# First channel tile's first two turns run inside the attention projection, and the last weight quarter split one step sooner

## Chip, cores and metric

One Trainium2 chip, all 8 cores, each running the same program on its own 256 of the 2048 tokens (a core shifts the sequence so that its own tokens stand last and fills the front with zero tokens). The cores exchange nothing. The metric is the device time in microseconds of the slowest core; below, "us" is microseconds.

## What is computed

One hybrid decoder block. What matters here is its beginning: the normed input times one wide weight matrix, of which some columns are the attention branch's values, keys and queries and others the convolved channels of the other branch.

```python
h = rms_norm(x, norm_w)                       # x: 2048 x 1024
proj = h @ w_in
(qkv_a, z_a, a_in, b_in, q_b, k_b, v_b, z_b, gate_a, gate_b) = jnp.split(proj, IN_SPLIT_IDX, axis=-1)
qkv_a = silu(causal_depthwise_conv(qkv_a, conv_w))      # 4 taps, per channel
q_b = rms_norm(q_b.reshape(B, T, DA_HEADS, 2, DA_QK_DIM), q_norm_w)
k_b = rms_norm(k_b.reshape(B, T, DA_HEADS, 2, DA_QK_DIM), k_norm_w)
...                                           # delta rule, differential attention, gates, output
```

## The kernel before

The program is a sequence of blocks, one per phase; at the end of a block all engines meet at a barrier, and every engine's instruction order within a block is written out by hand. Engines wait for each other by counters (semaphores). All products of the projections run as three matmuls per 128-row slice (`split3`): each float32 operand is split into a high part and the remainder, "hi" and "lo".

`phase_attn_proj` is the first block. Its turns `n` run over 34 token tiles: 16 of values (V), 16 of keys (K), 2 of queries (Q: n = 32 and 33). A K or Q turn is 24 matmuls of 128x512 on TensorE, then:

- ScalarE squares the result from PSUM (L411), VectorE sums and scales it (L480, L482), GpSimd takes the power -1/2 (L345), VectorE multiplies (L486, "normed", counter `s_kn`).
- TensorE transposes the normed tile (L505). It does this one turn late: `transpose(n-1)` stands behind the matmuls of turn n, and the last one, `transpose(33)`, stands alone at the block's end.
- ScalarE and VectorE write hi and lo of the transposed tile (L367, L433), also one turn late, and SyncE stores both to HBM (L332, k_s or q_s).

The weights of K and of Q come in four quarters through the staging tile `w_stage`. ScalarE writes a quarter's hi (L359) and VectorE its lo (L426). Three quarters are split at the start of the turn before the new kind begins (n = 31 for Q). The last quarter is split at the start of the new kind's first turn (n = 32), since its place is still read until turn 31's matmuls end.

When all of Q's quarters are split, SyncE loads the first two channel tiles' weights into `w_stage` (L321, 512 KB each). In SyncE's order this stands behind the stores of the last K tile (n = 31) and so behind that tile's lo.

`phase_chan_proj` is the second block. Its turns u project 128 channels over 512 tokens each (24 matmuls of 128x512); four turns make one channel tile with one weight tile, which ScalarE splits (L697) and VectorE finishes (L757). Each turn goes through ScalarE (first tap, L704), VectorE (three taps, L768), ScalarE (SiLU, L712), and two turns later a transposition on TensorE. TensorE may be up to three turns ahead of the taps. ScalarE starts the taps only when all stores of the first block have landed. SyncE opens the block with two stores of 1 MB each (L653, own_s) and then the third channel tile's weights (L649).

The end of the first block on TensorE, in the code before:

```python
                if n - 1 in order:
                    transpose(n - 1)
            ...
            transpose(len(tiles) - 1)
```

Of the kernel before, what the change touches and what calls it, by code (L numbers as in the profile page):

```python
# [15 lines left out]
F32 = mybir.dt.float32  # L16
F32R = mybir.dt.float32r
# [196 lines left out]
def phase_attn_proj(nc, k, ins, h_hi, h_lo, w_in, q_s, k_s, v_s):  # L214
# [21 lines left out]
    with ExitStack() as ctx:  # L236
# [14 lines left out]
        v_out = sb("v_out", [P, 2, WIDTH])  # L251
        ps = ctx.enter_context(nc.psum_tensor("ap_ps", [P, RING, NB], F32))
        psT = ctx.enter_context(nc.psum_tensor("ap_psT", [P, 2, NB], F32))
# [20 lines left out]
        def splits_at(n):  # L274


            all_but_last, last = range(PIECES - 1), range(PIECES - 1, PIECES)
            if n == 0:
                return [(tiles[0][0], range(PIECES))]
            return [(c, last) for c, f in first_of.items() if f == n] + [(c, all_but_last) for c, f in first_of.items() if f == n + 1]  # L280

# [68 lines left out]
        def _(act):  # L350
# [25 lines left out]
            def x_hi(t):  # L376
                for b in range(TB):
# [5 lines left out]
                    last.then_inc(s_xhi, 1)  # L383

            x_square(0)
            x_square(1)
            act.wait_ge(const.s_norm, 16)
            x_hi(0)
            for n, (cat, t) in enumerate(tiles):
                for of, pieces in splits_at(n):  # L390
                    split_w(of, pieces)
                if n == TT:
                    act.wait_ge(const.s_query, 1)
                if n == 0:
                    x_square(2)
                if cat == V_ and t + 1 < TT:
                    x_hi(t + 1)
                if cat == V_ and t + 3 < TT:
                    x_square(t + 3)
                act.wait_ge(s_mm, n + 1)  # L400
                if cat == V_:
                    if n >= 2:
                        act.wait_ge(s_vst[n % 2], n // 2 * 16)
                    bank = ps[:, n % 2 * 2, :]
                    nc.scalar.activation(k.ab[:, t, :], bank[:, 0:LOGITS], ACT.Copy)
                    nc.scalar.activation(v_out[:, n % 2, 0:VH - LOGITS], bank[:, LOGITS:VH], ACT.Copy).then_inc(s_va, 1)
                else:
                    m = order[n]
                    if m >= 2:
                        act.wait_ge(s_ss, m - 1)  # L410
                    nc.scalar.activation(sq[:, m % 2], ps[:, n % RING, :], ACT.Square).then_inc(s_sq, 1)  # L411
                if n - 1 in order:
                    hi(n - 1)
                if n == DECAY_TILE:
                    decay.scalar(act)
                if n == DECAY_TILE + 3:
                    decay.scalar_sums(act)
# [3 lines left out]
        def _(dve):  # L421
# [22 lines left out]
            def x_lo(t):  # L444
                for b in range(TB):
# [13 lines left out]
            for n, (cat, t) in enumerate(tiles):  # L459
                for of, pieces in splits_at(n):  # L460
                    split_w(of, pieces)
                if n == 0:
                    x_mean(2)
                if cat == V_ and t + 1 < TT:
                    x_lo(t + 1)
                if cat == V_ and t + 2 < TT:
                    x_scale(t + 2)
                if cat == V_ and t + 3 < TT:
                    x_mean(t + 3)
                if cat == V_:  # L470
                    dve.wait_ge(s_mm, n + 1)
                    if n >= 2:
                        dve.wait_ge(s_vst[n % 2], n // 2 * 16)
                    nc.vector.tensor_copy(v_out[:, n % 2, VH - LOGITS:WIDTH], ps[:, n % 2 * 2 + 1, 0:VH]).then_inc(s_vb, 1)
                else:
                    m = order[n]
                    dve.wait_ge(s_sq, m + 1)
                    if m >= 2:
                        dve.wait_ge(s_rs, m - 1)
                    nc.vector.tensor_reduce(ss[:, m % 2], heads(sq[:, m % 2]), AX_X, ALU.add).then_inc(s_ss, 1)  # L480
                    dve.wait_ge(s_ss, m + 1)
                    nc.vector.tensor_scalar(ss[:, m % 2], ss[:, m % 2], 1.0 / QK, EPS, ALU.mult, ALU.add).then_inc(s_ms, 1)  # L482
                    dve.wait_ge(s_rs, m + 1)
                    if m >= 2:
                        dve.wait_ge(s_tr, m - 1)
                    nc.vector.tensor_tensor(heads(kn[:, m % 2]), heads(ps[:, n % RING, :]),  # L486
                                            rs[:, m % 2, :, None].to_broadcast([P, 2 * HEADS, QK]), ALU.mult).then_inc(s_kn, 1)
                if n - 1 in order:
                    lo(n - 1)
                if n == TT // 2:  # L490
                    const.vector(dve)
                if n == DECAY_TILE:
                    dve.wait_ge(s_va, TT)
                    decay.vector(dve)
# [3 lines left out]
        def _(pe):  # L498
# [9 lines left out]
            def x_transpose(t):  # L508
                pe.wait_ge(s_xn, t + 1)
                for b in range(TB):  # L510
# [5 lines left out]
                    last.then_inc(s_xtr, 1)  # L516

            pe.wait_ge(const.s_made, len(const.MADE))
            x_transpose(0)
            for n, (cat, t) in enumerate(tiles):  # L520
# [13 lines left out]
                for c in range(KT):  # L534
                    if n == first_of[cat] and c % PIECE == 0:
                        pe.wait_ge(s_wlo, cat * PIECES + c // PIECE + 1)
                    stat = (h_hi[:, c, rows], h_lo[:, c, rows])
                    if cat == V_:
                        for half in range(2):
                            w = slice(half * VH, (half + 1) * VH)  # L540
                            last = split3(nc, ps[:, n % 2 * 2 + half, 0:VH], *stat, w_hi[:, c, w], w_lo[:, c, w], c == 0, c == KT - 1)
                    else:
                        w = slice(0, WIDTH)
                        last = split3(nc, ps[:, n % RING, :], *stat, w_hi[:, c, w], w_lo[:, c, w], c == 0, c == KT - 1)
                    if n + 1 in first_of.values() and (c + 1) % PIECE == 0 and c + 1 < KT:
                        last.then_inc(s_used, 1)
# [3 lines left out]
                if n == DECAY_TILE + 2:  # L550
                    decay.tensor(pe)
            transpose(len(tiles) - 1)


def phase_chan_proj(nc, k, h_hi, h_lo, w_in, a_s, qa_s, z_s, g_s):
# [47 lines left out]
    with ExitStack() as ctx:  # L603
# [11 lines left out]
        s_m = sem("mask_step")  # L615
        ps = ctx.enter_context(nc.psum_tensor("cp_ps", [P, BANKS * NB], F32))
        ps_own = ctx.enter_context(nc.psum_tensor("cp_ps_own", [P, OWN_BANKS, NB], F32))
# [9 lines left out]
        w_v = w_in.rearrange("(c p) n -> p c n", p=P)  # L627
        weights = lambda turn: [t[:, turn.tile % RING] for t in ((own_hi, own_lo) if turn.own else (kv_hi, kv_lo))]
        tile_no = {(t.own, t.tile): p for p, t in enumerate(tiles)}
# [14 lines left out]
        def _(sp):  # L644
            def load_w(p):
                if p >= RAW:
                    sp.wait_ge(s_wlo, p - RAW + 1)
                col = (own_col if tiles[p].own else kv_col)[tiles[p].tile]
                sp.dma_start(w_raw[:, p % RAW], w_v[:, :, col:col + P]).then_inc(s_w[p % RAW], 16)  # L649
# [39 lines left out]
        def _(act):  # L689
# [41 lines left out]

            for u in range(AHEAD):
                if turns[u].new_weights:
                    split_w(turns[u])
            act.wait_ge(k.s_taps, TAPS * 16)
# [16 lines left out]
        def _(dve):  # L752
            def split_w(turn):
                p = tile_no[turn.own, turn.tile]
                dve.wait_ge(s_whi, p + 1)
                hi, lo = weights(turn)
# [49 lines left out]

            for u in range(AHEAD):
                if turns[u].new_weights:
                    split_w(turns[u])
            for u in range(len(turns) + LAG):  # L810
# [13 lines left out]
        def _(pe):  # L824
            def project(turn):
                if turn.new_weights:
                    pe.wait_ge(s_wlo, tile_no[turn.own, turn.tile] + 1)

# [22 lines left out]
            def transpose(turn):  # L851
# [6 lines left out]
                last.then_inc(s_tr, 1)  # L858

            for u in range(len(turns) + LAG):  # L860
                if u < len(turns):
                    project(turns[u])
# [1189 lines left out]
def build(nc, ins, out):  # L2052
# [9 lines left out]
    with ExitStack() as ctx:  # L2062
# [21 lines left out]
        with ExitStack() as pc:  # L2084
            sb = lambda n, s, d=F32: pc.enter_context(nc.sbuf_tensor(n, s, d))
            h_hi, h_lo = sb("h_hi", [P, KT, SEQ], F32R), sb("h_lo", [P, KT, SEQ], F32R)

            k.w_stage = sb("w_stage", [P, KT * (WIDTH + 2 * HEADS)])
            k.chan_raw = k.w_stage[:, 0:CHAN_RAW * KT * P].rearrange("p (i c n) -> p i c n", i=CHAN_RAW, c=KT)
            phase_attn_proj(nc, k, ins, h_hi, h_lo, ins["w_in"], q_s, k_s, v_s)  # L2090
            phase_chan_proj(nc, k, h_hi, h_lo, ins["w_in"], a_s, qa_s, z_s, g_s)
# [37 lines left out]
```

## Time and profile before

| | |
|---|---|
| time, median of 3 runs | 878.11 us (877.07 to 928.58) |
| the profiled execution's own time | 879.08 us |
| its span, slowest core (core 6) | 877.2 us |
| spans of all cores | 866.4 to 877.2 us |
| TensorE busy, matmuls | 789.5 us, 90% of the span |
| TensorE weight loads | 697.6 us, 80% |
| VectorE | 510.7 us, 58% |
| ScalarE | 350.9 us, 40% |
| GpSimd | 166.2 us, 19% |
| DMA | 102.83 MB, mean 117 GB/s |

Read it so: the shares are averages over stages with different limits, so what a change in one place can give is read from the waits of that place. In the rows, PE is TensorE, DVE VectorE, ACT ScalarE, POOL GpSimd, SP SyncE, and SPq the DMAs that SyncE issues. Times are from the span's start. An arrow in brackets gives the idle time before an instruction and who ended it.

### The profile page before, as it was taken

How to read it: one execution, taken by the hardware profiler on the slowest of the kernel's cores; microseconds unless marked ns; L12 is line 12 of the kernel's file. 1: busy time of each engine (PE TensorE's matmuls, PEld its weight loads, DVE VectorE, ACT ScalarE, POOL GpSimd, SP SyncE). 2: the span in 40 equal slices, each digit the busy share in tenths (PEclk: the TensorE clock that was granted, in tenths of full speed). 3: DMA queues.
4: the chain of work that ended last, by engine and by line, in shares of the span. 5: the costliest groups of instructions: out<-in, count | busy, mean ns of one | idle time of the engine just before them, and what ended most of it. 6: DMA issues, size and time to landing. Idle time of an engine off the chain costs nothing. (4 is left out here: it accounts for less than half of the span.)

```text
span 877.2 us, 14074 instructions; the slowest of 8 cores (866.4 to 877.2 us)
## 1 busy us (share of the span) xinstructions
PE 789.5 (90%) x5493; PEld 697.6 (80%) x5506; DVE 510.7 (58%) x1017; ACT 350.9 (40%) x776; POOL 166.2 (19%) x168
## 2 busy tenths in 40 slices
PE   4899999999859999999999979969779969998597
PEld 4899998888748888788888879858779936777596
DVE  3554453433526677765454534994973658887681
ACT  4654532221323333433332336334233437774440
POOL 1101002732200111110000044220100033444330
PEclk9999999999979999999999999985976969999699
DMA  7544425233280334444635379421214969530351
GB/s 213 185 118 124 86 52 142 72 96 86 77 221 25 89 80 109 108 118 117 149 86 150 69 189 263 130 55 31 68 50 99 219 144 290 133 103 7 119 170 49
DMA packets 135074, 102.83 MB, mean 117 GB/s; under 512 B 14304, under 2 KB 122848, under 8 KB 134624
## 3 DMA queue, kind: packets, MB, share of 16 engines
q1 hardware_dynamic: 135008, 101.93, 45.2%
q8 instruction: 44, 0.72, 0.3%
q14 instruction: 22, 0.18, 0.1%
HBM read 73.07 MB, written 28.84 MB: 116 GB/s over the span
## 5 line engine op out<-in xcount | busy, mean ns | idle before, releaser
L59 PE MATMUL ap_ps<-ap_w_hi,h_hi 128*128 128x260 f32 (+1 forms) x400 | 134.6, 336 | 5.1 <-DVE ap_w_lo L426 3.7
L61 PE MATMUL ap_ps<-ap_w_hi,h_lo 128*128 128x260 f32 (+1 forms) x400 | 131.7, 329 | 0.0
L60 PE MATMUL ap_ps<-ap_w_lo,h_hi 128*128 128x260 f32 (+1 forms) x400 | 131.2, 328 | 0.0
L768 DVE SCALAR_TENSOR_TENSOR cp_acc<-cp_ps,taps,cp_acc 128x512 f32<-128x512 f32 (+2 forms) x96 | 71.9, 749 | 64.7 <-ACT cp_acc L704 62.4
L59 PE MATMUL cp_ps<-h_hi,cp_kv_hi 128*128 128x512 f32 x256 | 102.5, 400 | 5.3 <-DVE cp_kv_lo L757 5.3
L61 PE MATMUL cp_ps<-h_hi,cp_kv_lo 128*128 128x512 f32 x256 | 100.9, 394 | 0.0
L60 PE MATMUL cp_ps<-h_lo,cp_kv_hi 128*128 128x512 f32 x256 | 100.9, 394 | 0.0
L59 PEld LDWEIGHTS ap_ps<-ap_w_hi,h_hi 128*128 128x128 f32 x400 | 77.7, 194 | 11.9 <-DVE ap_w_lo L426 3.8
L61 PEld LDWEIGHTS ap_ps<-ap_w_hi,h_lo 128*128 128x128 f32 x400 | 77.5, 194 | 6.4
L60 PEld LDWEIGHTS ap_ps<-ap_w_lo,h_hi 128*128 128x128 f32 x400 | 77.7, 194 | 5.9
L59 PEld LDWEIGHTS cp_ps<-h_hi,cp_kv_hi 128*128 128x128 f32 x256 | 48.8, 191 | 14.9 <-DVE cp_kv_lo L757 5.5
L61 PEld LDWEIGHTS cp_ps<-h_hi,cp_kv_lo 128*128 128x128 f32 x256 | 48.6, 190 | 10.6
L59 PE MATMUL cp_ps_own<-h_hi,cp_own_hi 128*128 128x256 f32 (+1 forms) x184 | 53.8, 292 | 3.4 <-DVE cp_own_lo L757 3.4
L60 PEld LDWEIGHTS cp_ps<-h_lo,cp_kv_hi 128*128 128x128 f32 x256 | 48.8, 191 | 9.3
L712 ACT ACTIVATE cp_silu<-cp_acc 128x512 f32<-128x512 f32 (+1 forms) x36 | 21.9, 609 | 84.1 <-DVE cp_acc L768 84.1
L704 ACT ACTIVATE cp_acc<-cp_ps,taps 128x512 f32<-128x512 f32 x32 | 22.0, 686 | 83.2 <-PE cp_ps L61 83.1
L61 PE MATMUL cp_ps_own<-h_hi,cp_own_lo 128*128 128x256 f32 (+1 forms) x184 | 52.0, 282 | 0.0
L60 PE MATMUL cp_ps_own<-h_lo,cp_own_hi 128*128 128x256 f32 (+1 forms) x184 | 51.9, 282 | 0.0
L345 POOL TENSOR_TENSOR ap_rs<-ap_ss,minus_half 128x8 f32<-128x8 f32 x18 | 29.5, 1637 | 96.9 <-DVE ap_ss L482 96.9
L1691 ACT ACTIVATE at_E<-at_psS,at_negm 128x512 f32<-128x512 f32 (+1 forms) x64 | 42.4, 671 | 12.5 <-DVE at_negm L1745 12.3
L450 DVE SCALAR_TENSOR_TENSOR h_lo<-ap_psT,norm_w_sb,h_hi 128x128 fp32r<-128x128 f32 x128 | 34.5, 343 | 17.7 <-ACT h_hi L381 17.7
L1745 DVE TENSOR_REDUCE at_negm<-at_psS 128x2 f32<-128x1024 f32 (+1 forms) x32 | 38.0, 1187 | 10.8 <-PE at_psS L1859 10.8
(268 smaller groups left out, 1777.9 us busy)
## 6 DMA issues: line engine op xcount, KB each, us to landing
w_stage<-in_w_in SPq DMA_DIRECT2D x43, 512.0 KB, 6.2
ap_x_ring<-in_x SPq DMA_DIRECT2D x16, 512.0 KB, 5.3
k_s<-ap_x_ring SPq DMA_DIRECT2D x32, 256.0 KB, 2.8
a_s<-cp_out_t SPq DMA_DIRECT2D x32, 256.0 KB, 3.4
early_keys<-k_s SPq DMA_DIRECT2D x12, 512.0 KB, 20.7
v_s<-ap_v_out SPq DMA_DIRECT2D x16, 256.0 KB, 3.0
dl_K<-a_s SPq DMA_DIRECT2D x16, 256.0 KB, 5.6
dl_V<-a_s SPq DMA_DIRECT2D x16, 256.0 KB, 4.8
```

Source lines behind the costliest of these rows:

```text
L59: nc.tensor.matmul(out, w_hi, x_hi, start=first, stop=False)
L60: nc.tensor.matmul(out, w_hi, x_lo, start=False, stop=False)
L61: return nc.tensor.matmul(out, w_lo, x_hi, start=False, stop=last)
L345: nc.gpsimd.tensor_tensor(rs[:, m % 2], ss[:, m % 2], k.minus_half[:, 0:2 * HEADS], ALU.pow).then_inc(s_rs, 1)
L450: last = nc.vector.scalar_tensor_tensor(h_lo[:, c, t * P:(t + 1) * P], psT[:, b, i * P:(i + 1) * P], k.norm_w[:, c:c + 1], h, ALU.mult, AL ...
L704: nc.scalar.activation(acc[:, v % 2, 0:turn.width], bank(turn), ACT.Copy, scale=taps[:, tap_tile(turn), TAPS - 1:TAPS]).then_inc(s_tap3, 1)
L712: nc.scalar.activation(silu[:, v % 2, 0:turn.width], acc[:, v % 2, 0:turn.width], ACT.Silu).then_inc(s_silu, 1)
L768: nc.vector.scalar_tensor_tensor(part, bank(turn, back, start), taps[:, tap_tile(turn), TAPS - 1 - back:TAPS - back], part, ALU.mult, ALU. ...
L1691: nc.scalar.activation(E[:, b % EBUF, comp, c * NB:c * NB + width(b, c)], psS[:, x % S_RING, comp, 0:width(b, c)], ACT.Exp, bias=negm[:, b ...
L1745: nc.vector.tensor_reduce(negm[:, b % EBUF, :, c], psS[:, x % S_RING, :, 0:width(b, c)], AX_X, ALU.max, negate=True).then_inc(s_mx, 1)
```

## The change

Two things. First, Q's and K's last weight quarter is split at the end of the turn before, directly behind the copy or square that closes it (`last_split_at`), and not at the start of the new kind's first turn. Second, the first two of the channel projection's turns (tile 0, token groups 0 and 1) run in the first block. Their matmuls stand on both sides of `transpose(33)`: `chan_turn(0)`, `transpose(33)`, `chan_turn(1)`. For that:

- the four PSUM banks of both projections become one tile `proj_ps` that outlives the blocks, and the K and Q turns rotate through it with an offset of 2, so that banks 0 and 1 come free for the two channel turns once turns 30 and 31 are normed;
- tile 0's split weights get a place of their own, `chan_first`, in what was the third staging slot and the space behind it;
- ScalarE and VectorE split tile 0 at the start of turn 33 (`split_chan`), ahead of that turn's square and sum;
- the third channel tile's load has to wait until `chan_first` is read by all four turns of tile 0, and is issued one step later by SyncE;
- the second block skips the two turns and the split of tile 0.

The place of the SyncE load of the channel weights is not changed.

```diff
-        ps = ctx.enter_context(nc.psum_tensor("ap_ps", [P, RING, NB], F32))
+        ps = k.proj_ps[:, :].rearrange("p (r n) -> p r n", n=NB)
+        bank = lambda n: ps[:, (n + 2) % RING, :]
...
-            return [(c, last) for c, f in first_of.items() if f == n] + [(c, all_but_last) for c, f in first_of.items() if f == n + 1]
+            return [(c, all_but_last) for c, f in first_of.items() if f == n + 1]
+
+        def last_split_at(n):
+
+            return [(c, range(PIECES - 1, PIECES)) for c, f in first_of.items() if f == n + 1]
...
+            def split_chan():
+                act.wait_ge(k.s_chan[0], 16)
+                nc.scalar.activation(k.chan_first[0], k.chan_raw[:, 0], ACT.Copy).then_inc(k.s_first_hi, 1)
...
+                if n == len(tiles) - 1:
+                    split_chan()
...
-                    nc.scalar.activation(sq[:, m % 2], ps[:, n % RING, :], ACT.Square).then_inc(s_sq, 1)
+                    nc.scalar.activation(sq[:, m % 2], bank(n), ACT.Square).then_inc(s_sq, 1)
+                for of, pieces in last_split_at(n):
+                    split_w(of, pieces)
                 if n - 1 in order:
                     hi(n - 1)
...
+            def split_chan():
+                dve.wait_ge(k.s_first_hi, 1)
+                hi, lo = k.chan_first
+                nc.vector.tensor_tensor(lo, k.chan_raw[:, 0], hi.bitcast(F32), ALU.subtract).then_inc(k.s_first_lo, 1)
...
                     nc.vector.tensor_scalar(ss[:, m % 2], ss[:, m % 2], 1.0 / QK, EPS, ALU.mult, ALU.add).then_inc(s_ms, 1)
+                    for of, pieces in last_split_at(n):
+                        split_w(of, pieces)
                     dve.wait_ge(s_rs, m + 1)
...
+            def chan_turn(turn):
+                hi, lo = k.chan_first
+                t = slice(turn * NB, (turn + 1) * NB)
+                if turn == 0:
+                    pe.wait_ge(k.s_first_lo, 1)
+                pe.wait_ge(s_kn, NORMED - RING + turn + 1)
+                for c in range(KT):
+                    last = split3(nc, ps[:, turn, :], hi[:, c, :], lo[:, c, :], h_hi[:, c, t], h_lo[:, c, t], c == 0, c == KT - 1)
+                last.then_inc(k.s_first_mm, 1)
...
+            chan_turn(0)
             transpose(len(tiles) - 1)
+            chan_turn(1)
...
             def load_w(p):
-                if p >= RAW:
-                    sp.wait_ge(s_wlo, p - RAW + 1)
+                if p == RAW - 1:
+                    sp.wait_ge(s_mm, TG)
+                if p > RAW:
+                    sp.wait_ge(s_wlo, p - RAW)
...
-                while loaded < len(tiles) and tiles[loaded].at <= u + KV_AHEAD + 3:
+                while loaded < len(tiles) and tiles[loaded].at <= u + KV_AHEAD + 3 - (u < TG):
...
+            pe.wait_ge(k.s_first_mm, CHAN_AHEAD)
+            pe.sem_inc(s_mm, CHAN_AHEAD)
             for u in range(len(turns) + LAG):
-                if u < len(turns):
+                if CHAN_AHEAD <= u < len(turns):
                     project(turns[u])
```

VectorE from turn 31's three quarters on, before. L480, L482 and L486 are the sum, the scaling and the multiplication of a turn; L433 is the lo of the turn before; L426 is a weight quarter's lo.

```order
L426 TENSOR_TENSOR ap_w_lo<-w_stage,ap_w_hi 128x2x512 [waits ap_w_hi_ready] x3
L480 TENSOR_REDUCE ap_ss<-ap_x_ring 128x8 [waits ap_rstd_ready,ap_squared]
L482 TENSOR_SCALAR ap_ss<-ap_ss 128x8 [waits ap_summed]
L486 TENSOR_TENSOR ap_x_ring<-ap_ps,ap_rs 128x512 [waits ap_transposed,ap_rstd_ready]
L433 SCALAR_TENSOR_TENSOR ap_x_ring<-ap_psT,kw_col,ap_x_ring 128x512 [waits ap_hi_ready]
L426 TENSOR_TENSOR ap_w_lo<-w_stage,ap_w_hi 128x2x512 [waits ap_w_hi_ready]
L480 TENSOR_REDUCE ap_ss<-ap_x_ring 128x8 [waits ap_rstd_ready,ap_squared]
```

The same place on VectorE in the change (other line numbers, the same instructions), up to the sum of turn 33.

```order
L441 TENSOR_TENSOR ap_w_lo<-w_stage,ap_w_hi 128x2x512 [waits ap_w_hi_ready] x3
L504 TENSOR_REDUCE ap_ss<-ap_x_ring 128x8 [waits ap_rstd_ready,ap_squared]
L506 TENSOR_SCALAR ap_ss<-ap_ss 128x8 [waits ap_summed]
L441 TENSOR_TENSOR ap_w_lo<-w_stage,ap_w_hi 128x2x512 [waits ap_w_hi_ready]
L512 TENSOR_TENSOR ap_x_ring<-proj_ps,ap_rs 128x512 [waits ap_transposed,ap_rstd_ready]
L448 SCALAR_TENSOR_TENSOR ap_x_ring<-ap_psT,kw_col,ap_x_ring 128x512 [waits ap_hi_ready]
L504 TENSOR_REDUCE ap_ss<-ap_x_ring 128x8 [waits ap_rstd_ready,ap_squared]
L506 TENSOR_SCALAR ap_ss<-ap_ss 128x8 [waits ap_summed]
L512 TENSOR_TENSOR ap_x_ring<-proj_ps,ap_rs 128x512 [waits ap_transposed,ap_rstd_ready]
L448 SCALAR_TENSOR_TENSOR ap_x_ring<-ap_psT,kw_col,ap_x_ring 128x512 [waits ap_hi_ready]
L472 TENSOR_TENSOR chan_first<-w_stage,chan_first 128x1024 [waits first_channel_hi]
L504 TENSOR_REDUCE ap_ss<-ap_x_ring 128x8 [waits ap_rstd_ready,ap_squared]
```

The last quarter's lo moved ahead of the multiplication that waits for GpSimd and of the lo behind it, and the channel tile's lo (L472) is new ahead of turn 33's sum.

ScalarE at the end of the block, in the change: L424 is a turn's square, L374 the hi of the turn before, L394 the channel tile's hi.

```order
L424 ACTIVATE ap_x_ring<-proj_ps 128x512 [waits ap_summed,ap_projected]
L374 ACTIVATE ap_x_ring<-ap_psT,kw_col 128x512 [waits stored_keys_queries1,ap_transposed]
L394 ACTIVATE chan_first<-w_stage 128x1024 [waits chan_w0_loaded]
L424 ACTIVATE ap_x_ring<-proj_ps 128x512 [waits ap_summed,ap_projected]
L374 ACTIVATE ap_x_ring<-ap_psT,qw_col 128x512 [waits stored_keys_queries0,ap_transposed]
L374 ACTIVATE ap_x_ring<-ap_psT,qw_col 128x512 [waits stored_keys_queries1,ap_transposed]
```

L394 is new at this place; it waits for a DMA, and turn 33's square and both Q tiles' hi stand behind it.

TensorE in the change from the end of turn 33 on: L531 is a transposition, the rows with `chan_first` are `chan_turn(0)`.

```order
L63 MATMUL proj_ps<-ap_w_hi,h_lo 128x512
L531 MATMUL ap_psT<-ident,ap_x_ring 128x128 [waits ap_lo_ready,ap_normed]
L531 MATMUL ap_psT<-ident,ap_x_ring 128x128 x3
L61 MATMUL proj_ps<-h_hi,chan_first 128x512 [waits ap_normed,first_channel_lo]
L62 MATMUL proj_ps<-h_lo,chan_first 128x512
```

Before, the next `transpose` and then the barrier stood where the channel matmuls now stand; now the first of them waits for the channel tile's lo.

## Rows read from the trace of the kernel before

**Rows 1.** Cores: span and mean granted clock.
```profile
core 6: 877.2 us, clock 0.942
core 7: 876.1 us, clock 0.938
```
**Rows 2.** Waits of PE, 222 to 262 us: engine, tile, line, releaser: total, times, longest.
```profile
PE cp_ps L59 <- DVE cp_kv_lo L757: 5.3, 1, 5.3
PE ap_psT L505 <- DVE ap_x_ring L486: 3.6, 1, 3.6
PE ap_ps L59 <- DVE ap_w_lo L426: 2.5, 1, 2.5
```
**Rows 3.** Timeline of PE: start, length, instruction, count [idle before, releaser].
```profile
218.86 0.48 PE L59 MATMUL ap_ps<-ap_w_hi,h_hi 128*128 128x512 f32 x1
...
224.52 0.60 PE L505 MATMUL ap_psT<-ident,ap_x_ring 128*128 128x128 f32 x4
224.88 0.48 PE L59 MATMUL ap_ps<-ap_w_hi,h_hi 128*128 128x512 f32 x1
...
231.81 0.50 PE L59 MATMUL ap_ps<-ap_w_hi,h_hi 128*128 128x512 f32 x1 [2.51 <-DVE ap_w_lo L426]
...
245.12 0.66 PE L505 MATMUL ap_psT<-ident,ap_x_ring 128*128 128x128 f32 x4 [3.61 <-DVE ap_x_ring L486]
251.06 0.80 PE L59 MATMUL cp_ps<-h_hi,cp_kv_hi 128*128 128x512 f32 x1 [5.28 <-DVE cp_kv_lo L757]
...
259.11 0.39 PE L59 MATMUL cp_ps<-h_hi,cp_kv_hi 128*128 128x512 f32 x1
...
264.55 0.39 PE L59 MATMUL cp_ps<-h_hi,cp_kv_hi 128*128 128x512 f32 x1
```
**Rows 4.** Busy time in stretches, PE PEld DVE ACT POOL, then PEclk, DMA, GB/s.
```profile
251.30:256.00 4.70, 4.70 (x12) 3.64 (x13) 0.00 (x0) 0.00 (x0) 0.00 (x0) 0.50 1.08 346
...
290.00:300.00 10.00, 10.00 (x50) 8.24 (x49) 7.38 (x14) 2.61 (x5) 2.01 (x2) 1.00 0.34 80
```
**Rows 5.** Timeline of DVE around the start of the Q turns.
```profile
222.58 0.74 DVE L433 SCALAR_TENSOR_TENSOR ap_x_ring<-ap_psT,kw_col,ap_x_ring 128x512 fp32r<-128x512 f32 x1
...
227.36 0.17 DVE L482 TENSOR_SCALAR ap_ss<-ap_ss 128x8 f32<-128x8 f32 x1
229.28 0.69 DVE L486 TENSOR_TENSOR ap_x_ring<-ap_ps,ap_rs 128x512 f32<-128x512 f32 x1 [1.75 <-POOL ap_rs L345]
...
230.55 1.21 DVE L426 TENSOR_TENSOR ap_w_lo<-w_stage,ap_w_hi 128x1024 fp32r<-128x1024 f32 x1
```
**Rows 6.** Timeline of SP's DMA issues around the block's end.
```profile
238.87 0.91 SPq L332 DMA_DIRECT2D k_s<-ap_x_ring  x2
239.82 1.46 SPq L321 DMA_DIRECT2D w_stage<-in_w_in  x2
245.75 2.52 SPq L332 DMA_DIRECT2D q_s<-ap_x_ring  x4
248.83 0.60 SPq L653 DMA_DIRECT2D own_s<-h_hi  x1
```
**Rows 7.** Timeline of ACT: last quarter's hi, channel tile's hi, first tap.
```profile
225.78 1.06 ACT L359 ACTIVATE ap_w_hi<-w_stage 128x1024 fp32r<-128x1024 f32 x1
...
248.69 1.06 ACT L697 ACTIVATE cp_kv_hi<-w_stage 128x1024 fp32r<-128x1024 f32 x1 [2.19 <-PEq L236]
259.40 0.69 ACT L704 ACTIVATE cp_acc<-cp_ps,taps 128x512 f32<-128x512 f32 x1 [9.65 <-PE cp_ps L61]
```
**Rows 8.** DMA issue, core 6, 239.77 to 240.02 us: count, KB, us to landing.
```profile
w_stage<-in_w_in SPq DMA_DIRECT2D x1, 512.0 KB, 6.5
```
**Rows 9.** The same load on core 0, issued at 241.49 us.
```profile
w_stage<-in_w_in SPq DMA_DIRECT2D x1, 512.0 KB, 4.7
```
**Rows 10.** The same load on core 7, issued at 240.00 us.
```profile
w_stage<-in_w_in SPq DMA_DIRECT2D x1, 512.0 KB, 7.9
```
**Rows 11.** Core 6, issues of 250 to 252 us: the third channel tile's load.
```profile
w_stage<-in_w_in SPq DMA_DIRECT2D x1, 512.0 KB, 11.2
```

More of the change, by code:

```diff
@@ L42 @@
 CHAN_FIRST = (WIDTH, WIDTH + P)
+CHAN_AHEAD = 2
+CHAN_FREE = CHAN_RAW - 1
 COL_AB = 4 * WIDTH
@@ L274, in splits_at @@
         def splits_at(n):
-            all_but_last, last = range(PIECES - 1), range(PIECES - 1, PIECES)
+            all_but_last = range(PIECES - 1)
             if n == 0:
                 return [(tiles[0][0], range(PIECES))]
-            return [(c, last) for c, f in first_of.items() if f == n] + [(c, all_but_last) for c, f in first_of.items() if f == n + 1]
+            return [(c, all_but_last) for c, f in first_of.items() if f == n + 1]
+        def last_split_at(n):
+            return [(c, range(PIECES - 1, PIECES)) for c, f in first_of.items() if f == n + 1]
         @block.sync
@@ L403, in _ @@
                         act.wait_ge(s_vst[n % 2], n // 2 * 16)
-                    bank = ps[:, n % 2 * 2, :]
-                    nc.scalar.activation(k.ab[:, t, :], bank[:, 0:LOGITS], ACT.Copy)
-                    nc.scalar.activation(v_out[:, n % 2, 0:VH - LOGITS], bank[:, LOGITS:VH], ACT.Copy).then_inc(s_va, 1)
+                    first = ps[:, n % 2 * 2, :]
+                    nc.scalar.activation(k.ab[:, t, :], first[:, 0:LOGITS], ACT.Copy)
+                    nc.scalar.activation(v_out[:, n % 2, 0:VH - LOGITS], first[:, LOGITS:VH], ACT.Copy).then_inc(s_va, 1)
                 else:
@@ L461, in _ @@
                     split_w(of, pieces)
+                if n == len(tiles) - 1:
+                    split_chan()
                 if n == 0:
@@ L482, in _ @@
                     nc.vector.tensor_scalar(ss[:, m % 2], ss[:, m % 2], 1.0 / QK, EPS, ALU.mult, ALU.add).then_inc(s_ms, 1)
+                    for of, pieces in last_split_at(n):
+                        split_w(of, pieces)
                     dve.wait_ge(s_rs, m + 1)
@@ L485, in _ @@
                         dve.wait_ge(s_tr, m - 1)
-                    nc.vector.tensor_tensor(heads(kn[:, m % 2]), heads(ps[:, n % RING, :]),
+                    nc.vector.tensor_tensor(heads(kn[:, m % 2]), heads(bank(n)),
                                             rs[:, m % 2, :, None].to_broadcast([P, 2 * HEADS, QK]), ALU.mult).then_inc(s_kn, 1)
@@ L543, in _ @@
                         w = slice(0, WIDTH)
-                        last = split3(nc, ps[:, n % RING, :], *stat, w_hi[:, c, w], w_lo[:, c, w], c == 0, c == KT - 1)
+                        last = split3(nc, bank(n), *stat, w_hi[:, c, w], w_lo[:, c, w], c == 0, c == KT - 1)
                     if n + 1 in first_of.values() and (c + 1) % PIECE == 0 and c + 1 < KT:
@@ L551, in _ @@
                     decay.tensor(pe)
+            assert bank(len(tiles) - RING).offset == ps[:, 0, :].offset
+            chan_turn(0)
             transpose(len(tiles) - 1)
+            chan_turn(1)
 def phase_chan_proj(nc, k, h_hi, h_lo, w_in, a_s, qa_s, z_s, g_s):
@@ L615, in phase_chan_proj @@
         s_m = sem("mask_step")
[L616 removed]
+        ps = k.proj_ps
         ps_own = ctx.enter_context(nc.psum_tensor("cp_ps_own", [P, OWN_BANKS, NB], F32))
@@ L627, in phase_chan_proj @@
         w_v = w_in.rearrange("(c p) n -> p c n", p=P)
-        weights = lambda turn: [t[:, turn.tile % RING] for t in ((own_hi, own_lo) if turn.own else (kv_hi, kv_lo))]
+        weights = lambda turn: k.chan_first if turn is first_tile(turn) else [t[:, turn.tile % RING] for t in ((own_hi, own_lo) if turn.own else (kv_hi, kv_lo))]
+        first_tile = lambda turn: turn if not turn.own and turn.tile == 0 else None
         tile_no = {(t.own, t.tile): p for p, t in enumerate(tiles)}
@@ L730, in gate @@
                     nc.scalar.activation(row[:, r % ROWS], bank(turn), ACT.Tanh, scale=0.5).then_inc(s_tanh, 1)
-            for u in range(AHEAD):
-                if turns[u].new_weights:
-                    split_w(turns[u])
             act.wait_ge(k.s_taps, TAPS * 16)
@@ L754, in split_w @@
                 p = tile_no[turn.own, turn.tile]
-                dve.wait_ge(s_whi, p + 1)
+                dve.wait_ge(s_whi, p)
                 hi, lo = weights(turn)
@@ L805, in gate @@
                 nc.vector.tensor_scalar(row[:, r % ROWS], row[:, r % ROWS], 1.0, 0.5, ALU.add, ALU.mult).then_inc(s_row, 1)
-            for u in range(AHEAD):
-                if turns[u].new_weights:
-                    split_w(turns[u])
             for u in range(len(turns) + LAG):
@@ L826, in project @@
                 if turn.new_weights:
-                    pe.wait_ge(s_wlo, tile_no[turn.own, turn.tile] + 1)
+                    pe.wait_ge(s_wlo, tile_no[turn.own, turn.tile])
                 if turn.own and turn.no >= OWN_BANKS:
@@ L2086, in build @@
             h_hi, h_lo = sb("h_hi", [P, KT, SEQ], F32R), sb("h_lo", [P, KT, SEQ], F32R)
-            k.w_stage = sb("w_stage", [P, KT * (WIDTH + 2 * HEADS)])
+            stage = [P, KT * (WIDTH + 2 * HEADS)]
+            with ExitStack() as whole:
+                k.w_stage = whole.enter_context(nc.sbuf_tensor("w_stage", stage, F32))
+            sb("chan_raw_place", [P, CHAN_FREE * KT * P])
+            first = sb("chan_first", [P, 2, KT, P], F32R)
+            k.chan_first = [first[:, part] for part in range(2)]
+            sb("w_stage_end", [P, stage[1] - (CHAN_FREE + 2) * KT * P])
             k.chan_raw = k.w_stage[:, 0:CHAN_RAW * KT * P].rearrange("p (i c n) -> p i c n", i=CHAN_RAW, c=KT)
+            k.s_first_hi, k.s_first_lo, k.s_first_mm = (ctx.enter_context(nc.semaphore("first_channel_" + n)) for n in ("hi", "lo", "projected"))
+            k.proj_ps = pc.enter_context(nc.psum_tensor("proj_ps", [P, NB * 4], F32))
             phase_attn_proj(nc, k, ins, h_hi, h_lo, ins["w_in"], q_s, k_s, v_s)
```

## Prediction

> **What bounds the kernel now.** I began with the cores. Core 6 is the slowest and core 7 is 1.1 us behind it [rows 1]. So the argument is made for core 6 and then checked on core 7. The chain that ended last covers only the output stage and says nothing about this place. So I read TensorE's waits around the seam of the two projections. Three waits stand there: 2.5 us for the last quarter of Q's weights, 3.6 us for turn 33's normed tile, and 5.3 us for the channel tile's lo [rows 2]. The timeline of TensorE shows where they lie and what a turn costs without them: 6.02 us from 218.86 to 224.88, of which 0.36 us are the transpositions [rows 3]. The channel projection's second turn, with no wait, takes 264.55 - 259.11 = 5.44 us, and its first takes 259.11 - 251.06 = 8.05 us. The reason is the clock: after the waits the granted clock is 0.50, the 1.2 GHz level, from 251.3 to 256.0 us, and in the middle of the phase it is 1.00, the 2.4 GHz level [rows 4]. From 259 us on TensorE is the bound: 10.00 us busy of 10.00, VectorE 7.38 [rows 4]. A microsecond won before turn 2 of the channel projection (264.55 us) should therefore last to the end.
>
> **Part 1, the last weight quarter.** Before, VectorE did turn 31's sum and scaling (done at 227.36 + 0.17 = 227.53), waited 1.75 us for GpSimd, multiplied, wrote a lo, and only then split the quarter at 230.55 [rows 5]. In the change the split stands behind the scaling. Its hi was ready by 225.78 + 1.06 = 226.84 even in the old order [rows 7], so lo runs from 227.53 and is done after 1.21 us, at 228.74. TensorE came to the quarter at 231.81 - 2.51 = 229.30 [rows 3]. The 2.5 us wait is gone, with 0.56 us to spare. The split now lies where VectorE waited for GpSimd, so the multiplication keeps its place at 229.28. Turn 33 then starts one period after 224.88 + 6.02 = 230.90 at the latest, without the slow clock that the wait had brought; its matmuls end at 236.56 and the transposition of tile 32 at 236.92.
>
> **Part 2, when the channel weights land.** This is the step that decides. The load is issued behind the stores of the last K tile, and these wait for that tile's lo. In steady state that lo ends 222.58 + 0.74 - 218.86 = 4.46 us after the next turn's start [rows 3, 5], so here at 230.90 + 4.46 = 235.36. The two stores take SyncE 239.82 - 238.87 = 0.95 us [rows 6], and the load is issued at 236.31, 3.5 us earlier than before. On core 6 it took 6.5 us to land [rows 8], hence 242.81. ScalarE then splits at once, since nothing but this load holds it. From its start to TensorE's first channel matmul it was 251.06 - 248.69 = 2.37 us [rows 3, 7], so `chan_turn(0)` starts at 245.18. TensorE thus idles from 236.92 to 245.18, 8.3 us. The two turns were put there to cover turn 33's tail, and they do, but they uncover the load. The bounds of the landing are 4.7 us on core 0 [rows 9] and 11.2 us for a load of the same size behind the 2 MB of own_s [rows 11]. I take core 6's own 6.5, since the same stores precede it.
>
> A page of the Trainium skill, "DMA: Bandwidth & Descriptors", section "Anatomy of one DMA — SWDGE (gpsimd) path", fits a transfer as about 2.0 us plus its bytes over 436 GB/s. For 512 KB that is an estimate of 3.2 us, by which the gain below would be 3.3 us larger. No row here agrees; the load took 4.7 to 7.9 us [rows 8 to 10].
>
> **Part 3, the two turns.** `chan_turn(0)` comes after an 8.3 us wait, so I give it the old first turn's 8.05 us: it ends at 253.23. Bounds: 5.44 us if the clock stays up, twice that, 10.88, if it is down throughout. The page "TensorE: Matmul & The Clock Gate" of the same skill, section "HAM oscillation — how this bites in real kernels", says that waits on DMA between batches of matmuls put the array back to its slow rate each time. It speaks against this change, and the trace agrees with its 0.50 after the wait; without it the sum would be 2.6 us better.
>
> Turn 33's square waits on ScalarE behind the channel tile's hi, and its sum on VectorE behind the lo. With them wait both Q tiles' hi and lo, and SyncE's q stores behind these. All of it starts by 245.2. Before, the tile was ready 3.6 us after TensorE had run out of work [rows 2]; even with a microsecond or two on top it is ready near 250, under `chan_turn(0)`. Uncovered it would cost those 3.6 us again. Then come `transpose(33)`, 0.36 us, to 253.59, and `chan_turn(1)`, 5.44 us, to 259.03.
>
> **Part 4, the barrier.** Before, it lay inside a wait; now TensorE arrives last and pays for it between turns 1 and 2. From SyncE's last issue to its first in the new block it was 248.83 - (245.75 + 2.52) = 0.56 us [rows 6]. I take that. It is bounded by 0 and by ScalarE's 2.19 us at that place [rows 7], most of which was waiting for others. So turn 2 starts at 259.59.
>
> **Hidden at no cost.** The third channel tile's load now waits for the end of turn 3, near 271 us, and is needed only by turn 8, four turns of 5.44 us later, 22 us; even at 11.2 us to land it is hidden. Behind that wait on SyncE stand the first turns' stores, whose data is not ready earlier. The bank rotation only renames. ScalarE's first tap stood at 259.40 [rows 7] and now follows the barrier at 259.59; it is covered, because TensorE needs its result only behind turn 2, 5.44 us later.
>
> **Sum for core 6.** 264.55 - 259.59 = 5.0 us. In parts: chan_turn(0) starts 251.06 - 245.18 = 5.9 us earlier, less 0.36 for the transposition that moved behind it and 0.56 for the barrier. On core 7 the load took 7.9 us [rows 10], 1.4 us more, so its gain is 3.6: 876.1 - 3.6 = 872.5, against 877.2 - 5.0 = 872.2 on core 6. The slowest core's span falls by 877.2 - 872.5 = 4.7 us. Against the profiled execution's 879.08 that is 874.4. The median of the runs, 878.11, lies 0.97 below that execution, so as a median I predict 873.4.
>
> **Rivals.**
> - *The load lands sooner or the clock recovers sooner.* At core 0's 4.7 us on all cores, core 6 gains 6.8 us: 871.3 as a median; with the clock never down 2.6 more, 868.7. For: core 0's load had the same stores ahead of it. Against: core 6 and core 7 had the later landings, and they set the time.
> - *The load lands late, and the kernel is slower.* Its place is ScalarE's wait ahead of turn 33's square. The gain is gone when the load takes 6.5 + 5.0 = 11.5 us. At 14 us core 6 loses 2.5: 880.6. For: 11.2 was seen [rows 11]. Against: that one had 2 MB ahead of it, this one only the K stores.
> - *The taps pace the second block.* Then an earlier TensorE gives nothing, and the first tap at 259.59 instead of 259.40 makes 878.3. Against: VectorE 7.38 of 10.00 us [rows 4].
> - *The change does all that it says, and nothing is uncovered.* Were the load there at 236.92, turn 2 would start at 236.92 + 5.44 + 0.36 + 5.44 + 0.56 = 248.72, a gain of 15.8: 862.3. Against: SyncE's order, unchanged.
>
> **How the numbers follow.** Forecast 0.62 (landing 5.2 to 8 us, gain 3.5 to 6.3). Sooner 0.16, late load 0.09, taps 0.07, uncovered nothing 0.03, and 0.03 for what I don't see. The range takes the forecast, most of the sooner case, and runs that differ by a microsecond: 869.0 to 877.5. Even 15.8 us is less than 2% of 878 (17.6 us), about what a measurement of this kernel can tell from no change: within 2% has 0.98, and either side 0.01.
>
> **What would show it.** In the new trace: no wait for Q's last quarter and a turn 33 at 230.9; the channel load issued near 236.3; a TensorE wait of about 8 us ahead of `chan_turn(0)`, released by the channel tile's lo, with 0.50 clock after it; no wait at `transpose(33)`; a gap of 0.5 to 1 us between the channel turns 1 and 2; turn 2 near 259.6. The prediction is wrong if the load is issued or lands at another time than 236.3 and 242.8, if turn 33's tail outlasts `chan_turn(0)`, or if a later phase waits for something that does not move with TensorE.

## The result and the profile after

The changed kernel takes 872.63 us, median of 7 runs, against 878.33 us for the kernel before in the same runs. The ratio of the two is 0.9932, with a 95% interval of 0.9914 to 0.9951: 6.0 us less, 4.3 to 7.6. That is less than 2% but clear of the measurement's own spread. The prediction was 873.4 us, 4.7 us less, range 869.0 to 877.5. (Both kernels have a second, slower state in some executions: the ratios here leave such runs out, the medians, unless said, do not.)

The slowest core of the profiled execution is now core 3. These are rows of the cores view, the answer to [rows 1].

```profile
core 3: 870.4 us, clock 0.945
...
core 6: 861.9 us, clock 0.945
core 7: 866.2 us, clock 0.945
```

Core 6 fell by 15 us and core 3 by 4, so which core is slowest says little; in the execution of before the cores began turn 31 up to 4.9 us apart (214.60 to 219.48). The seam itself is therefore compared on each core from a common point: from the first matmul of turn 31 to the first matmul of channel turn 2, on TensorE's timeline. Below this is called the stretch. Before, on core 6, that is 264.55 - 218.86 = 45.7 us [rows 3]. In the change, on core 3, it is 259.40 - 218.82 = 40.6 us (rows below).

TensorE's waits in the changed kernel from 222 to 270 us, core 3 (engine, tile, line, releaser: total, times, longest), the answer to [rows 2]:

```profile
PE proj_ps L61 <- DVE chan_first L472: 7.6, 1, 7.6
PE proj_ps L61 <- PEq L238: 0.5, 1, 0.5
PE ap_psT L531 <- DVE ap_x_ring L512: 0.2, 1, 0.2
```

The three waits of 2.5, 3.6 and 5.3 us are gone, and one of 7.6 us for the channel tile's lo stands in their place. (PEq is TensorE's own instruction sequencer; its 0.5 us stand at the barrier.) Its neighbours on TensorE's timeline, the answer to [rows 3]:

```profile
218.82 0.48 PE L61 MATMUL proj_ps<-ap_w_hi,h_hi 128*128 128x512 f32 x1
...
230.89 0.66 PE L531 MATMUL ap_psT<-ident,ap_x_ring 128*128 128x128 f32 x4 [0.23 <-DVE ap_x_ring L512]
...
236.99 0.60 PE L531 MATMUL ap_psT<-ident,ap_x_ring 128*128 128x128 f32 x4
245.15 0.79 PE L61 MATMUL proj_ps<-h_hi,chan_first 128*128 128x512 f32 x1 [7.56 <-DVE chan_first L472]
...
252.83 0.60 PE L531 MATMUL ap_psT<-ident,ap_x_ring 128*128 128x128 f32 x4
253.18 0.48 PE L61 MATMUL proj_ps<-h_hi,chan_first 128*128 128x512 f32 x1
...
258.53 0.39 PE L63 MATMUL proj_ps<-h_hi,chan_first 128*128 128x512 f32 x1
259.40 0.47 PE L61 MATMUL proj_ps<-h_hi,chan_first 128*128 128x512 f32 x1 [0.48 <-PEq L238]
```

Read from above: turn 31's start, turn 32's end, turn 33's end, `chan_turn(0)` from 245.15 to 252.83, `transpose(33)` with no wait, `chan_turn(1)` from 253.18, and turn 2 behind the barrier at 259.40. The load that TensorE waited for, on SyncE and on ScalarE, the answers to [rows 6] and [rows 7], and what hangs on it on VectorE:

```profile
236.37 1.46 SPq L328 DMA_DIRECT2D w_stage<-in_w_in  x2
249.02 6.86 SPq L339 DMA_DIRECT2D q_s<-ap_x_ring  x4
259.36 0.60 SPq L695 DMA_DIRECT2D own_s<-h_hi  x1
```

```profile
242.78 1.06 ACT L394 ACTIVATE chan_first<-w_stage 128x1024 fp32r<-128x1024 f32 x1 [10.51 <-DMA w_stage<-in_w_in]
243.74 0.58 ACT L424 ACTIVATE ap_x_ring<-proj_ps 128x512 f32<-128x512 f32 x1
...
259.46 0.69 ACT L746 ACTIVATE cp_acc<-proj_ps,taps 128x512 f32<-128x512 f32 x1 [5.30 <-PEq L897]
```

```profile
234.65 0.74 DVE L448 SCALAR_TENSOR_TENSOR ap_x_ring<-ap_psT,kw_col,ap_x_ring 128x512 fp32r<-128x512 f32 x1
243.87 1.23 DVE L472 TENSOR_TENSOR chan_first<-w_stage,chan_first 128x1024 fp32r<-128x1024 f32 x1 [8.48 <-ACT chan_first L394]
...
247.64 0.69 DVE L512 TENSOR_TENSOR ap_x_ring<-proj_ps,ap_rs 128x512 f32<-128x512 f32 x1 [1.75 <-POOL ap_rs L352]
```

Issued at 236.37, landed 6.4 us later, taking the start of ScalarE's split as the landing. On VectorE: tile 31's lo, whose end releases the stores ahead of the load, the channel tile's lo, and turn 33's multiplication. On ScalarE turn 33's square (L424) stands behind the split. The clock, in stretches behind the wait and in `chan_turn(1)` (the last three columns are the granted clock, DMA share, GB/s), the answer to [rows 4]:

```profile
245.20:248.00 2.80, 2.80 (x7) 2.22 (x8) 1.02 (x3) 0.00 (x0) 1.64 (x1) 0.50 0.00 0
...
253.30:258.00 4.70, 4.70 (x23) 3.87 (x22) 0.75 (x1) 0.69 (x1) 0.00 (x0) 1.00 0.41 112
```

### The profile page after: what moved, and what is told of

Its sections match the earlier page's. It is cut to its first block and busy times, and to the rows that moved or that the text cites. A ratio compares the mean times of both kernels' runs of the same rounds, so it can differ in the third digit from the quotient of the medians.

```text
span 870.4 us, 14089 instructions; the slowest of 8 cores (860.3 to 870.4 us)
## 1 busy us (share of the span) xinstructions
PE 787.4 (90%) x5506; PEld 696.5 (80%) x5506; DVE 509.5 (59%) x1017; ACT 350.2 (40%) x776; POOL 163.9 (19%) x168
## 5 line engine op out<-in xcount | busy, mean ns | idle before, releaser
L61 PE MATMUL proj_ps<-ap_w_hi,h_hi 128*128 128x260 f32 (+1 forms) x400 | 133.3, 333 | 3.5 <-DVE ap_w_lo L441 1.8
L63 PE MATMUL proj_ps<-ap_w_hi,h_lo 128*128 128x260 f32 (+1 forms) x400 | 130.6, 327 | 0.0
L62 PE MATMUL proj_ps<-ap_w_lo,h_hi 128*128 128x260 f32 (+1 forms) x400 | 130.1, 325 | 0.0
L807 DVE SCALAR_TENSOR_TENSOR cp_acc<-proj_ps,taps,cp_acc 128x512 f32<-128x512 f32 (+2 forms) x96 | 72.0, 750 | 55.8 <-ACT cp_acc L746 53.3
L61 PE MATMUL proj_ps<-h_hi,cp_kv_hi 128*128 128x512 f32 x224 | 88.8, 396 | 0.0
L63 PE MATMUL proj_ps<-h_hi,cp_kv_lo 128*128 128x512 f32 x224 | 87.5, 391 | 0.0
L62 PE MATMUL proj_ps<-h_lo,cp_kv_hi 128*128 128x512 f32 x224 | 87.4, 390 | 0.0
L61 PEld LDWEIGHTS proj_ps<-ap_w_hi,h_hi 128*128 128x128 f32 x400 | 76.7, 192 | 10.0 <-DVE ap_w_lo L441 2.4
L63 PEld LDWEIGHTS proj_ps<-ap_w_hi,h_lo 128*128 128x128 f32 x400 | 76.6, 191 | 6.3
L62 PEld LDWEIGHTS proj_ps<-ap_w_lo,h_hi 128*128 128x128 f32 x400 | 76.7, 192 | 5.9
L62 PEld LDWEIGHTS proj_ps<-h_lo,cp_kv_hi 128*128 128x128 f32 x224 | 42.2, 188 | 7.9
L1729 ACT ACTIVATE at_E<-at_psS,at_negm 128x512 f32<-128x512 f32 (+1 forms) x64 | 42.5, 671 | 12.6 <-DVE at_negm L1783 12.4
```

Of the source, the lines that this page charges most:

```text
L61: nc.tensor.matmul(out, w_hi, x_hi, start=first, stop=False)
L62: nc.tensor.matmul(out, w_hi, x_lo, start=False, stop=False)
L63: return nc.tensor.matmul(out, w_lo, x_hi, start=False, stop=last)
L807: nc.vector.scalar_tensor_tensor(part, bank(turn, back, start), taps[:, tap_tile(turn), TAPS - 1 - back:TAPS - back], part, ALU.mult, ALU. ...
L1729: nc.scalar.activation(E[:, b % EBUF, comp, c * NB:c * NB + width(b, c)], psS[:, x % S_RING, comp, 0:width(b, c)], ACT.Exp, bias=negm[:, b ...
```

## The experiments

All in one table. The stretch is that from turn 31 to channel turn 2, median and range over the 8 cores of one profiled execution; the gain is one minus the ratio, times the median of before beside it (878.33, and 879.4 to 879.5 in the later runs). Differences of stretches in the text are taken before rounding.

| kernel | stretch, us | ratio (95%) | gain, us |
|---|---|---|---|
| before | 45.6 (44.3 to 45.8) | | |
| the change | 40.0 (39.1 to 42.2) | 0.9932 (0.9914 to 0.9951) | 6.0 |
| e1, sooner split only | 41.7 (41.6 to 42.5) | 0.9976 (0.9956 to 0.9997) | 2.1 |
| e2, moved turns only | 44.7 (43.0 to 46.1) | 0.9978 (0.9964 to 0.9991) | 1.9 |
| e3, change and early load | 30.6 (30.6 to 31.0) | 0.9839 (0.9822 to 0.9856) | 14.2 |
| e4, the same, load by quarter | 30.6 (30.6 to 30.7) | 0.9835 (0.9818 to 0.9852) | 14.5 |
| e5, sooner split and early load | 41.6 (41.6 to 41.8) | 0.9958 (0.9936 to 0.9980) | 3.7 |
| e6, change, tail before split | 40.2 (39.4 to 42.9) | 0.9939 (0.9917 to 0.9961) | 5.4 |

**The sooner split alone (e1).** The kernel before, with `last_split_at` and its three call sites from the change and nothing else:

```diff
...
-            return [(c, last) for c, f in first_of.items() if f == n] + [(c, all_but_last) for c, f in first_of.items() if f == n + 1]
+            return [(c, all_but_last) for c, f in first_of.items() if f == n + 1]
...
+        def last_split_at(n):
...
+            return [(c, range(PIECES - 1, PIECES)) for c, f in first_of.items() if f == n + 1]
...
```

> The kernel before with the sooner split of the last weight quarter alone; the channel turns stay in their own block. My theory: what the whole change gains comes from the channel weights' load being issued about 3.5 us sooner and from the old block end being overlapped, and the sooner split alone already moves everything up to the block's end by about 4 us (2.5 us of wait and the slow clock behind it). Then the first channel matmul comes about 4 us earlier on a core than the 5.9 us wait-to-wait gain of the whole change, less nothing for the barrier: turn 2 of the channel projection near 260.4 us on a core that stood at 264.55 before, and a median near 874. Rival, that the two moved turns carry the gain: then this kernel gains only the 2.5 us wait or less, and stands at 876 to 878.

TensorE's waits from 222 to 262 us on its slowest core:

```profile
PE cp_ps L59 <- DVE cp_kv_lo L767: 5.3, 1, 5.3
PE ap_psT L515 <- DVE ap_x_ring L496: 3.9, 2, 3.6
```

The quarter's wait is gone, and the two waits at the block's end are what they were. The stretch is 3.8 us shorter at the median, as expected. The median time is not: 877.4 us (876.3 over the runs that enter the ratio) stands above the expected 874, and it and the gain of 2.1 us lie where the rival put them, at 876 to 878 and under 2.5 us. The time can't decide between the two, since the gain's interval is 0.3 to 3.9. The mean of the eight cores' spans scatters less; over the same runs it falls by 3.2 us (874.3 to 871.1). With the stretch, that speaks for the theory.

**The moved turns alone (e2).** The change, with the last quarter at its old place:

```diff
...
-            return [(c, all_but_last) for c, f in first_of.items() if f == n + 1]
...
+            return [(c, last) for c, f in first_of.items() if f == n] + [(c, all_but_last) for c, f in first_of.items() if f == n + 1]
-        def last_split_at(n):
...
-            return [(c, range(PIECES - 1, PIECES)) for c, f in first_of.items() if f == n + 1]
+        last_split_at = lambda n: []
```

> The changed kernel with the last weight quarter split at its old place, so only the two channel turns are moved. My theory: the load is issued at its old time, 239.8 us, lands 6.5 us later, and TensorE starts the first channel turn 2.4 us behind that, near 248.7; with the turn's 8.05, 0.36, 5.44 and 0.5 us, turn 2 starts near 263.0 instead of 264.55. The gain is about 1.5 us: a median of 876.5 to 877. GpSimd's power of turn 31 takes 1.64 us again and not 2.54, since VectorE is idle during it. Rival, that the moved turns carry the gain: 873 to 874.

TensorE's waits on its slowest core, from 222 to 262 us:

```profile
PE proj_ps L61 <- DVE chan_first L470: 8.5, 1, 8.5
PE proj_ps L61 <- DVE ap_w_lo L439: 2.5, 1, 2.5
```

and the load's issue, its landing and TensorE's timeline there:

```profile
239.44 1.46 SPq L326 DMA_DIRECT2D w_stage<-in_w_in  x2
```

```profile
246.85 1.06 ACT L392 ACTIVATE chan_first<-w_stage 128x1024 fp32r<-128x1024 f32 x1 [11.47 <-DMA w_stage<-in_w_in]
```

```profile
249.22 0.79 PE L61 MATMUL proj_ps<-h_hi,chan_first 128*128 128x512 f32 x1 [8.51 <-DVE chan_first L470]
...
264.11 0.47 PE L61 MATMUL proj_ps<-h_hi,chan_first 128*128 128x512 f32 x1 [0.48 <-PEq L238]
```

The moved turns trade 3.6 and 5.3 us of waiting for 8.5 us of waiting. The gain is 1.9 us, about the 1.5 expected. On two cores, 1 and 3, the stretch is 46.1 us, longer than on any core of the kernel before (45.8 at most): the load took 7.6 and 7.4 us there (on core 3 it was issued at 239.44, and TensorE started 2.4 us after the landing, at 249.22). So without the sooner issue the moved turns can lose time on a core. The prediction's rival of the late load priced a load that lands late though it is issued sooner; that was not seen.

**The early load (e3).** The change, with the load moved two tiles forward in SyncE's order:

```diff
-                if n == first_of[Q_]:
+                if n == first_of[Q_] - 2:
                     sp.wait_ge(s_wlo, 3 * PIECES)
                     for i, col in enumerate(CHAN_FIRST):
```

> The changed kernel with the load of the first two channel tiles issued ahead of the store of K tile 30 and not behind that of tile 31; it still waits until all of Q's quarters are split. My theory (the load is what TensorE waits for): issue near 228.7 us, landing near 235.2, first channel turn near 237.6 with at most 0.5 us of wait and with the full clock, turn 2 near 249.5 instead of 259.4. A median near 863, 9 to 10 us below the changed kernel. Rival, that turn 33's tail or the Q stores take over the wait: TensorE then waits at the last transposition or ScalarE's first tap holds the second block, and the gain is 5 us or less.

TensorE's waits on its slowest core, 222 to 262 us, and the load's issue and split there:

```profile
PE proj_ps L61 <- PEq L238: 0.5, 1, 0.5
PE ap_psT L531 <- DVE ap_x_ring L512: 0.2, 1, 0.2
```

```profile
228.18 1.00 SPq L328 DMA_DIRECT2D w_stage<-in_w_in  x2
```

```profile
232.44 1.06 ACT L394 ACTIVATE chan_first<-w_stage 128x1024 fp32r<-128x1024 f32 x1 [0.63 <-DMA w_stage<-in_w_in]
```

Nothing but the barrier and 0.2 us are left. The granted clock stays at the upper level:

```profile
230.00:250.00 20.00, 19.29 (x90) 15.49 (x90) 7.46 (x13) 5.16 (x8) 3.27 (x2) 1.00 0.57 153
```

The stretch is 9.3 us shorter than in the change, and the median time 866.26 us (865.1 over the runs that enter the ratio); by the ratio that is 14.2 us less than before, 8 more than the change. This shows that the load was what TensorE waited for. On this core it landed after 4.3 us (232.44 - 228.18), on the eight cores after 4.0 to 6.6, against 4.7 to 7.2 in the change. No store of the K tiles was issued right ahead of it here; whether that makes the difference is not shown.

**The load by quarters (e4).**

```diff
-                if n == first_of[Q_]:
-                    sp.wait_ge(s_wlo, 3 * PIECES)
+                if n == first_of[Q_] - 2:
                     for i, col in enumerate(CHAN_FIRST):
+                        sp.wait_ge(s_wlo, 2 * PIECES + i + 1)
...
                 act.wait_ge(k.s_chan[0], 16)
+                act.wait_ge(s_wlo, 3 * PIECES)
```

> As the kernel with the load two tiles earlier, but each of the two loads waits only for the weight quarters whose place it takes (the first quarter for the first, the second for the second), and ScalarE's split of the channel tile waits for the rest. My theory: issue near 224.5 us, landing by 232.5 even at 7.9 us, so the first channel turn starts when TensorE is free, near 237.2, with no wait on any core. 0 to 1 us better than the kernel before it in this list on the slowest core: a median of 862 to 863. Rival: the loads beside the K stores of tiles 29 and 30 and the split of Q's quarters slow these down, and it is no better or worse than that kernel.

The stretch is 30.6 us on every core, where e3 had one core at 31.0. The medians over the runs that enter the ratios, 865.2 and 865.1, are not told apart; there was no wait left for e4 to remove. Both stand 2 to 3 us above what I expected, beside a kernel before that also ran 1.2 us above its earlier median.

**The sooner split and the early load, without the moved turns (e5).** The kernel e1 with the first edit of e3.

> The sooner split of the last quarter and the load of the channel weights two K tiles earlier, but the channel turns in their own block as in the kernel before. My theory: in that order the load was never what TensorE waited for; it waits for turn 33's normed tile (3.6 us) and for the barrier and the split behind it (5.3 us), and so the early load gives nothing: from the first matmul of turn 31 to channel turn 2 it takes 41.7 us as with the sooner split alone (45.6 in the kernel before, 30.6 with the turns moved and the load early), and the median is within 1.5 us of 877. Rival, that the early load carries the gain by itself and the moved turns are beside the point: 31 to 36 us for that stretch, and a median under 872.

TensorE's waits on its slowest core, 222 to 262 us:

```profile
PE cp_ps L59 <- DVE cp_kv_lo L767: 5.3, 1, 5.3
PE ap_psT L515 <- DVE ap_x_ring L496: 3.8, 2, 3.6
```

The waits are those of e1 to a tenth, and the stretch to 0.2 us. In the old block order an earlier load reaches nothing: it ends behind the tail and the barrier anyway.

**The tail ahead of the split (e6).** The change with `split_chan` behind turn 33's square on ScalarE and behind its multiplication on VectorE:

```diff
-                if n == len(tiles) - 1:
-                    split_chan()
...
                     nc.scalar.activation(sq[:, m % 2], bank(n), ACT.Square).then_inc(s_sq, 1)
+                if n == len(tiles) - 1:
+                    split_chan()
...
```

> The changed kernel with the channel tile's split placed behind turn 33's square on ScalarE and behind its multiplication on VectorE, so that turn 33's tail is not held by the load. My theory: the held tail lies under the first channel turn and costs nothing, so the first channel turn still starts 2.4 us behind the landing, the stretch from turn 31 to channel turn 2 stays at 39 to 42 us, and the time is that of the changed kernel within 0.3%. Rival, that the held tail costs: up to 3.6 us less.

VectorE on its slowest core: the multiplication of turn 33 is now done before the channel tile's lo, where in the change it came after it.

```profile
240.08 0.69 DVE L510 TENSOR_TENSOR ap_x_ring<-proj_ps,ap_rs 128x512 f32<-128x512 f32 x1 [1.75 <-POOL ap_rs L352]
244.87 1.23 DVE L472 TENSOR_TENSOR chan_first<-w_stage,chan_first 128x1024 fp32r<-128x1024 f32 x1 [4.10 <-ACT chan_first L394]
```

Stretch and time are those of the change within their spread. The finer evidence is in the change itself: `transpose(33)` has no wait on any core there. The tail held behind the load cost nothing, as the prediction had it.

## Why the prediction was right, point by point

- **Part 1, the quarter.** Right: its wait is gone. That is Q's quarter; K's was never waited for, TensorE's only wait from 60 to 222 us being 1.4 us for a V copy, before and after. One detail was wrong. "The multiplication keeps its place at 229.28": it came at 230.14, since GpSimd's power took longer (last section). So turn 33 ended at 236.99 instead of 236.56; 0.23 us of that is listed as a wait, at the transposition of tile 31. It did not move the load: its issue hangs on tile 31's lo, which stands on VectorE behind turn 32's multiplication and ended at 235.39 (235.36 forecast).
- **Part 2, the load.** Issue 236.37 (236.31 forecast), landing after 6.4 us (6.5), `chan_turn(0)` at 245.15 (245.18). The wait is 7.6 us, not 8.3, because TensorE came to it 0.4 us later and the row counts from the modelled end of the transposition. That the moved turns leave the load uncovered was the deciding step; e3 shows it.
- **Part 3, the turns.** `chan_turn(0)` took 252.83 - 245.15 = 7.68 us (8.05 taken), at 0.50 clock behind the wait. Turn 33's tile was normed at 247.64 + 0.69 = 248.33 (near 250 forecast), 4.5 us before `transpose(33)`, which did not wait.
- **Part 4, the barrier.** From 258.53 to 259.40 it is 0.87 us between two matmuls that are otherwise 0.23 us apart: 0.64 us, 0.56 forecast.
- **Sum.** Turn 2 at 259.40, forecast 259.59, on cores that began turn 31 at the same time (218.82 on core 3 now, 218.86 on core 6 before). The mean stretch of the eight cores fell from 45.4 to 40.3 us, 5.1 us against 5.0 forecast for core 6. Core 6 itself came to 39.6, 6.1 us less, with a landing of 5.1 us; core 7 won the 3.6 us that were forecast for it.
- **Hidden at no cost.** Right: the third channel tile's load was issued at 271.06 (near 271 forecast), and from 264 to 420 us TensorE's waits in the change are those of the kernel before, 2.4 to 2.5 us on every core.
- **What was weak, and luck.** The step from core 6 and core 7 to the slowest core assumed that each core meets the same landing again. Core 7's load took 7.2 us (7.9 before) and core 0's 7.2 (4.7), from issue to split in the change. So a core's landing in one execution does not carry over to the next, and the slowest core was neither 6 nor 7 but 3. Core 7's span fell by 9.9 us where its stretch fell by 3.6, as the rest of its span differed too. The sum came out near because the landing taken, 6.5 us, was near the eight cores' mean of 5.9; that core 3's times agree with core 6's forecast to 0.2 us is luck.
- **Rivals.** The taps did not pace the second block: the first tap stands at 259.46, and what e3 won in the stretch came out at the end within the interval (14.9 us against 14.2, 12.7 to 15.7). "Nothing uncovered" was priced at 15.8 us with 0.03; e3 and e4, which make it true, gain 14.2 and 14.5.

**How the two halves add.** In the stretch the sooner split is worth 3.8 us alone, the moved turns 0.9, both 5.6; the time gives 2.1, 1.9 and 6.0 us. Which half gives more is not shown. The intervals of the time, 0.3 to 3.9 and 0.8 to 3.2, overlap, and the 0.9 comes from one execution whose cores lie between 43.0 and 46.1. By the mean of the eight cores' spans the two are 3.2 and 2.5 us. The moved turns' larger worth, 41.6 - 30.6 = 11.0 us, appears only with the early load (e5 against e3), and the early load's 9.3 us only with the moved turns. These differences are clear of the spread.

**Still open.** Why e1 gained 2.1 us by the slowest core where its stretch gave 3.8. Nothing shows that time is given back later: from channel turn 2 to the end the eight cores took 609.7 us on average before, 610.2 in e1 and 609.6 in e3, and by the mean of the cores' spans e1 gained 3.2 and e5, with the same stretch, 4.1. What sets this load's landing, 4.0 to 7.9 us over the cores of before, the change and e3, was not tried.

## What to carry to other kernels

When work is moved into a gap, ask what that work itself waits for, and follow its input back through the issuing queue's order, not only through the engine that computes: here 7.6 us of an uncovered load replaced 8.9 us of other waits. An edit that looks worthless in the old order (the early load) and one that looks small (the moved turns) can be worth 11 us of the stretch together; try such pairs together before dropping either. And compare a seam from a common point on every core, since the slowest core's span mixes in where each core stood before.

## What was not expected of the hardware

GpSimd's power of turn 31 on 128x8 values took 2.54 us in the change, where it takes 1.64 us in the turns around it. VectorE ran the quarter's lo, a subtraction with two inputs in SBUF, at the same time (1.22 us from 227.40). GpSimd in the change, then VectorE there, and GpSimd in e2, where the lo stands later and VectorE was idle during the power:

```profile
220.27 1.64 POOL L352 TENSOR_TENSOR ap_rs<-ap_ss,minus_half 128x8 f32<-128x8 f32 x1 [4.38 <-DVE ap_ss L506]
227.57 2.54 POOL L352 TENSOR_TENSOR ap_rs<-ap_ss,minus_half 128x8 f32<-128x8 f32 x1 [5.67 <-DVE ap_ss L506]
```

```profile
227.40 1.22 DVE L441 TENSOR_TENSOR ap_w_lo<-w_stage,ap_w_hi 128x1024 fp32r<-128x1024 f32 x1
230.14 0.69 DVE L512 TENSOR_TENSOR ap_x_ring<-proj_ps,ap_rs 128x512 f32<-128x512 f32 x1 [1.53 <-POOL ap_rs L352]
```

```profile
226.81 1.64 POOL L350 TENSOR_TENSOR ap_rs<-ap_ss,minus_half 128x8 f32<-128x8 f32 x1 [5.66 <-DVE ap_ss L504]
```

The lo ends at 228.62, 1.05 us after the power began, and the power came out 0.90 us longer. The 2.54 us stands on all eight cores of every run with the sooner split, and in neither run without it. The Trainium skill has a rule for this: "GPSIMD Engine Reference", section "1. Specifications", says that GpSimd's SBUF interfaces are shared with VectorE and contend with its instructions of two SBUF inputs. The rows agree with it; I had not asked, when the split was moved into VectorE's wait for GpSimd, whether the two could run beside each other.
